# Hybrid Mamba-2 and windowed-attention layer on eight cores: one more score pair of each near step computed between the convolution blocks, and an earlier B transpose in the last tile pair

### What does this kernel compute?

```python
h = rms_norm(x, norm_in_g)
proj = jnp.einsum('bsd,de->bse', h, w_in)           # 1024 -> 5152
z, xbc, dt_raw, q, k, v, ga = jnp.split(proj, PROJ_SPLITS, axis=-1)
xbc = silu(depthwise_conv5(xbc) + conv_b)           # lax.conv_general_dilated in the source
xs, Bm, Cm = jnp.split(xbc, [D_SSM, D_SSM + SSM_GROUPS * D_STATE], axis=-1)
dt = softplus(dt_raw + dt_bias)
y = ssd_chunked(xh, dt_f, A_f, Bm, Cm) + rev(ssd_chunked(rev(xh), rev(dt_b), A_b, rev(Bm), rev(Cm)))
y = y + d_skip * xh                                 # chunks of 128, 16 heads of 64
y_ssd = rms_norm(y * silu(z), ssd_norm_g)           # in two groups
# attention: 16 heads, 4 key heads, each block of 128 queries sees 384 keys
logits = jnp.einsum('bqkgd,btkd->bkgqt', qb, kb) * scale + bias
m = jnp.maximum(jnp.max(logits, axis=-1, keepdims=True), s)
p = jnp.exp(logits - m)
denom = jnp.sum(p, axis=-1, keepdims=True) + jnp.exp(s - m)
o = jnp.einsum('bkgqt,btkd->bqkgd', p, vb) / denom
y_attn = rms_norm(o * silu(ga), attn_norm_g)
out = rms_norm(x + concat(y_ssd, y_attn) @ w_out, final_norm_g)
```

### What was edited?

In a near step the slots compute score pairs 0 to 10 instead of 0 to 11, slot 12 none, and five pairs (11 to 15) instead of four stand between the convolution blocks: pairs 11 and 12 behind the third block, 13 and 14 behind the fifth, 15 behind the sixth. VectorE takes the maxima of pairs 11 to 14 there, that of pair 15 at the end of slot 0 of the next step. ScalarE takes the exponentials of pairs 11 to 13 in slot 0 and of 14 and 15 in slot 1 of the next step. The transposes and products with V of the pairs 10 and 11 move from slot 13 and the next step's slot 1 to its slots 0 and 3, and the division of that half from slot 2 to 4. In step 32 the transpose of B for u = 1 is issued in slot 4, behind the state products that last read its buffer, and that for u = 0 stays in slot 7.

```diff
     def qslot(t, s):
         r = s if t == NS else s - 1
-        return [16 * (t - NF - 1) + r] if att(t) and 0 <= r < (16 if t == NS else 12) else []
+        return [16 * (t - NF - 1) + r] if att(t) and 0 <= r < (16 if t == NS else 11) else []
     def qconv(t):
-        return [16 * (t - NF - 1) + r for r in range(12, 16)] if att(t) and t < NS else []
+        return [16 * (t - NF - 1) + r for r in range(11, 16)] if att(t) and t < NS else []
     def pvslot(t, s):
-        return listed(t, s, 8, {4: 0, 5: 1, 6: 4, 7: 5}, {0: 7, 1: 8, 2: 10, 3: 11},
+        return listed(t, s, 8, {4: 0, 5: 3, 6: 4, 7: 5}, {0: 7, 1: 8, 2: 10, 3: 11},
     def ptslot(t, s):
-        return listed(t, s, 8, {6: 1, 7: 2}, {0: 4, 1: 6, 2: 8, 3: 10, 4: 12, 5: 13},
+        return listed(t, s, 8, {5: 0, 6: 1, 7: 2}, {0: 4, 1: 6, 2: 8, 3: 10, 4: 12},
     def oslot(t, s):
-        return listed(t, s, 4, {2: 2, 3: 6}, {0: 9, 1: 12}, {0: 11, 1: 15, 2: 18, 3: 20})
+        return listed(t, s, 4, {2: 4, 3: 6}, {0: 9, 1: 12}, {0: 11, 1: 15, 2: 18, 3: 20})
     def pslot(t, s):
-        before = [q for q in (qconv(t - 1) if att(t) else []) if (q - 12) % 16 // 2 == s]
+        qs = qconv(t - 1) if att(t) else []
+        before = {0: qs[0:3], 1: qs[3:5]}.get(s, [])
         return before + (qslot(t, s - 1) if s >= 1 else [])
...
-    def sp_Bt(c):
-        for u in (1, 0):
+    def sp_Bt(c, us=(1, 0)):
+        for u in us:
             sp.wait_ge(*freed(c, "c4"))
-            sp.wait_ge(s_st, nst(c))
+            sp.wait_ge(s_st, nst(c - 1, 0) if us == (1,) else nst(c))
             sp.dma_start_transpose(out=Bt[u][:], in_=flat(xbcT[c % 2][:, u, 8:10, :])).then_inc(s_Bt[u], 16)
...
                 if t == NS:
                     if s == 2:
                         sp_xst(NS - 1)
+                    if s == 4:
+                        sp_Bt(NS - 1, (1,))
                     if s == 7:
-                        sp_Bt(NS - 1)
+                        sp_Bt(NS - 1, (0,))
                     sp_early(10 + s)
...
             for k, b in enumerate(corder(t - 1)):
                 pe_conv(t - 1, b)
-                if k in (2, 4):
-                    for q in qs[k - 2:k]:
-                        pe_qk(q)
+                for q in {2: qs[0:2], 4: qs[2:4], 5: qs[4:5]}.get(k, []):
+                    pe_qk(q)
...
                 for H in oslot(t, s):
                     dv_o(H)
-                for q in qslot(t, s):
-                    dv_max(q)
+                if s > 0:
+                    for q in qslot(t, s):
+                        dv_max(q)
...
                     dv_dtsum(t)
+                if s == 0 and att(t):
+                    for q in qconv(t - 1)[4:5] + qslot(t, 0):
+                        dv_max(q)
                 if s == 11 and t < NF:
                     dv_dec(t)
-            for q in qconv(t):
+            for q in qconv(t)[0:4]:
                 dv_max(q)
```

### What does the profiler show before the change?

The page is one execution under the profiler, slowest core; times in us unless marked ns, Lnnn a source line. Parts: engine busy times, 40 slices in busy tenths (PEclk is TensorE's granted clock), DMA queues, the critical chain, the costliest instruction groups (busy, mean ns, idle before and its releaser), DMA issues.

```text
span 1698.2 us, 53275 instructions; the slowest of 8 cores (1679.1 to 1698.2 us)
## 1 busy us (share of the span) xinstructions
PE 1481.4 (87%) x15728; PEld 1011.1 (60%) x15728; DVE 1221.4 (72%) x2961; ACT 1167.2 (69%) x2633; POOL 661.0 (39%) x838
## 2 busy tenths in 40 slices
PE   0698888889989999999999975899999999999996
PEld 0477667777767777777777752444444444444443
DVE  2467666438867787877787765787878888788884
ACT  4476666648878888888887773566666666666664
POOL 2011100001222222222222222477777777777775
PEclk9699999999999999999999986999999999999998
DMA  8789997348988999899988799877667776677663
GB/s 231 205 207 263 249 278 171 79 94 154 188 194 192 197 191 199 202 192 197 199 201 176 156 207 217 224 180 167 175 169 188 182 175 176 167 187 180 181 168 99
DMA packets 489060, 316.62 MB, mean 186 GB/s; under 512 B 417712, under 2 KB 424208, under 8 KB 488080
## 3 DMA queue, kind: packets, MB, share of 16 engines
q1 hardware_dynamic: 488784, 313.22, 79.0%
HBM read 139.60 MB, written 72.88 MB: 125 GB/s over the span
## 4 chain that ended last, share of the span: by engine, by line
PE 50%; issue 12%; DVE 11%; ACT 9%; DMA 9%; SPq 7%; POOL 1%; DVEq 1%; ACTq 0%; POOLq 0%
PE PJ L587 16%; PE PJ L1593 8%; PE PJ L1611 7%; PE QP L749 4%; DMA xf<-x 3%; PE QP L1652 3%; SPq L471 3%; DVE Lt L1806 2%; ACT P L933 2%; PE PX L655 2%; PE QP L1639 2%; PE PX L771 2%; DMA stg<-w_in 1%; DVE LG L1183 1%; DVE CBm L1796 1%
## 5 line engine op out<-in xcount | busy, mean ns | idle before, releaser
L587 PE MATMUL PJ<-hT,w_sb 128*128 128x256 bf16 x4128 | 501.3, 277 | 23.5 <-DVE xpad L1065 9.5
L587 PEld LDWEIGHTS PJ<-hT,w_sb 128*128 128x128 bf16 x4128 | 401.7, 99 | 92.2 <-issue 33.3
L1183 DVE CUSTOM_DVE_ANT_0 LG<-QP,biasQ_sb,nsk 128x384 f32<-128x384 f32 (+1 forms) x512 | 288.7, 607 | 95.0 <-PE QP L749 90.0
L933 ACT ACTIVATE P<-LG,nm 128x384 bf16<-128x384 f32 (+1 forms) x512 | 306.1, 599 | 67.3 <-DVE nm L1183 48.9
L1593 PE MATMUL PJ<-wzg,hTc 128*128 128x512 bf16 x1024 | 244.8, 382 | 0.6 <-DMA hTc<-hTs 0.6
L1611 PE MATMUL PJ<-wo,catT 128*128 128x512 bf16 x1024 | 242.7, 381 | 0.7 <-DMA catT<-catbf 0.6
L1806 DVE SCALAR_TENSOR_TENSOR Lt<-QP,CBm 128x512 bf16<-128x512 f32 x256 | 175.5, 685 | 59.6 <-ACT QP L1715 51.4
L1593 PEld LDWEIGHTS PJ<-wzg,hTc 128*128 128x128 bf16 x1024 | 98.1, 98 | 115.6 <-issue 10.2
L1611 PEld LDWEIGHTS PJ<-wo,catT 128*128 128x128 bf16 x1024 | 98.8, 98 | 113.5 <-issue 4.0
L749 PE MATMUL QP<-KTz,QT 128*128 128x384 bf16 (+2 forms) x672 | 128.1, 300 | 37.8 <-ACT xbcT L920 31.5
L1715 ACT ACTIVATE QP<-QP 128x512 f32<-128x512 f32 x256 | 149.0, 583 | 17.0 <-PE QP L1652 16.9
(11 more groups left out here) (165 smaller groups left out, 2983.0 us busy)
## 6 DMA issues: line engine op xcount, KB each, us to landing
xf<-x SPq DMA_DIRECT2D x64, 512.0 KB, 5.7
xr<-x SPq DMA_DIRECT2D x32, 512.0 KB, 4.7
os<-ob SPq DMA_DIRECT2D x31, 512.0 KB, 3.6
oc<-os SPq DMA_DIRECT2D x31, 512.0 KB, 5.7
out<-fin SPq DMA_DIRECT2D x31, 512.0 KB, 3.4
stg<-w_in SPq DMA_DIRECT2D x24, 512.0 KB, 6.4
xbcs<-xbcT SPq DMA_DIRECT2D x32, 384.0 KB, 5.4
xbc<-xbcs SPq DMA_DIRECT2D x32, 384.0 KB, 4.2
```

Of the source, the lines that this page charges most:

```text
L587: m = pe.matmul(out[:, c * 256:(c + 1) * 256].rearrange("p (a b) -> p a b", a=2), w_sb[:, kc, col + c * 128:col + (c + 1) * 128], hT[t % 3 ...
L933: ac.activation(P4[g % 3][:, (q % 2) * 2 + par, c0:384], LG[q % 4][:, par, c0:384], AF.Exp, scale=-1.0, bias=nm[m % 2][:, h:h + 1], accum_ ...
L1183: dv.tensor_tensor_reduce(out=LG[q % 4][:, par, c0:384], in0=QK[2 * (q % 2) + par][:, c0:384], in1=biasQ[:, h, c0:384], scale=-1.0, scalar ...
```

### How long did it take before?

| | |
|---|---|
| time, median of 3 runs | 1694.93 us (1692.17 to 1696.14) |
| profiled execution | 1699.27 us, span 1698.2 us on the slowest core (1679.1 to 1698.2) |
| PE busy | 1481.4 us, 87% |
| DVE busy | 1221.4 us, 72% |
| ACT busy | 1167.2 us, 69% |
| POOL busy | 661.0 us, 39% |

### Did it help?

The kernel needs nearly the same time, 0.46% less.

The changed kernel takes 1686.93 us against 1693.76 us for the kernel before beside it (medians of 12 runs each), ratio 0.9954 with a 95% interval of 0.9933 to 0.9975. The ratio compares the fast runs alone (one run before, at 1845.48 us, and two after, at 1831.58 and 1837.65 us, had one half of the chip at a lower granted clock), and so it stands for about 7.8 us less where the two medians differ by 6.8 us. The forecast was 1682 us, in a range of 1670 to 1692.

A forecast was written before the change was run, and what follows sets the result against it. The prediction took TensorE and one handover from ScalarE to hold the near steps. A net 0.8 us times fifteen, 12 us, plus 1 us from the last step gave 13 us less: 1682 us, range 1670 to 1692.

The forecast's parts named there:

- which wait is worth something: Near steps, behind the third convolution block: TensorE's 2.10 us wait for ScalarE's table load and first eviction nearly closes.
- the pair "given back" before the next projection: Near steps, before the next step's projection: the extra score pair there gives back 0.6 us of the closed wait.
- the head of the next step: Start of the next step: five pairs of exponentials instead of four, where VectorE and TensorE already waited; 0.4 us taken off.
- the forecast's rival: Fifth pair at the step's start delays probability transposes and four-buffer LG ring, 1.5 us a step; about 1699 us; slower: 0.08.
- the last step is worth next to nothing: Last step, TensorE's 9.38 us stand for a B transpose: issued about 8 us earlier, the end hardly moves; 1 us counted.

### Why was the prediction right in direction and range, and its gain too high by two thirds?

The forecast was 13 us less: 12 us from fifteen near steps at 0.8 us each, 1 us from the last step. Measured are about 7.8 us less (ratio 0.9954, interval 0.9933 to 0.9975), and the 14 steps between the marks in steps 17 and 31 hold 8.1 us of it, 0.58 us each.

**Main cause.** TensorE's stand behind the third convolution block closes. There the next score pair waited for ScalarE to load the Silu table and evict the first block: 2.10 us a near step before, 0.47 us after. With it goes a fall of the clock: before, TensorE's granted clock fell from 1.00 to 0.50 right behind that stand in 33 of 112 near steps, and such a step took 41.81 us where the others took 40.50 us, with the same stand of 2.10 us; after, 2 steps had a fall, none of them there. Of the 0.58 us a step, about 0.34 us is an estimate of the clock's share (33 x 1.31 us before and 2 x 2.62 us after, over 112 steps), and 0.24 us is what the steps at full clock gained (40.50 to 40.26 us). With the transpose of B for the last step put back, the ratio was 0.9961 (0.9947 to 0.9976), so the gain is that of the near steps.

The stand closes from both sides. ScalarE comes to the load without pair 11's exponentials; with that half alone the stand was 0.91 us, 3 steps had a fall of the clock, and the step was 0.24 us shorter, all of it by the clock: at full clock it took 40.60 us. The time of that kernel was 0.9994 of the time before (0.9970 to 1.0017). TensorE puts pair 11's scores into the wait, which needs no evicted bank; that is the other 0.34 us.

**Step right: which wait is worth something.** The forecast read it from the waits of TensorE in the near steps alone, put what remains at 0.3 us, and 0.47 us remained. The table load came sooner because two exponentials no longer stand in front of it, as forecast, though by less: the half with the exponentials alone took 1.19 us off the stand, where the forecast had the load 1.7 us sooner.

**Step missing: the clock.** The forecast had no term for it. Without the clock's share the 14 steps would have won 3.4 us and not 8.1 us (0.24 us each, the same estimate). That the time fell well inside the range is in part luck.

On the table load, the Trainium skill, "ScalarE: Activation LUTs", section "What ACT_TABLE_LOAD costs", gives about 1283 ns and a drain of about 1380 ns, together 2.66 us for a switch. The trace has the 1283 ns (683.16 us, 1.28 us); but the first eviction starts at 684.56 us, 1.40 us behind the load's start, and ScalarE's work before the load, a copy into QT, ends at 683.14 us, as the load begins. The measurement decides: a switch costs 1.40 us here.

**Step wrong: the pair "given back" before the next projection.** The forecast took off 0.6 us because pair 15 now stands between the last block and the next K projection. That is no cost: the pair is moved from slot 12 and not added. With a fifth LG buffer and the pair in the same place, TensorE was busy for 36.56 us in a step at full clock, as before the change. The size was high too: in the kernel before, the scores of two pairs took 0.81 us (at 703.53 us), not 0.66 us for one.

**Step mis-sized: the head of the next step.** The forecast took off 0.4 us there. Measured are 1.34 us more of named waits: for XXd 0.46 us (0.58 to 1.04), for maxima 0.69 us (0.02 to 0.71), for the transposed exponentials 0.19 us (0.19 to 0.38). The ring of four LG buffers stood in the forecast's rival, at 1.5 us a step in all, but not in its sum. Pair 15's maximum writes the LG buffer that pair 11's exponentials still have to read, so VectorE takes it behind the K copy, and the scores of the new step wait for it.

The sum of the near step comes out so: 1.63 us won at the stand, less 1.34 us, plus 0.16 us of short waits that went away, plus 0.13 us less busy time, is 0.58 us. In the busy time two things meet: the falls of the clock took 0.42 us less (0.46 to 0.04 us a step), and at full clock TensorE was busy 0.28 us longer (36.56 to 36.84 us), which the fifth LG buffer takes away again; what makes it was not followed. The forecast's 0.8 us is so near to 0.58 us because its errors worked against each other: 0.6 us taken off for nothing and the clock's 0.34 us left out on one side, 0.9 us of real cost left out on the other.

**What holds the head of the step.** Not the ring of four LG buffers alone: with a fifth (its room taken from an unused output of ScalarE), the waits for maxima fell from 0.71 to 0.13 us, those for the pT transposes rose from 0.38 to 1.26 us, and the step was 40.40 us (40.31 us without it). At full clock it was 40.05 us (40.26 us without it), but 11 of 112 steps had a fall of the clock, 9 of them behind a stand for pT. The transposes of three late groups meet the step's four bulk stores, issued just ahead of them in the same queue: 3.03 us of queue time each and 6.2 us to landing, against 1.50 us and 3.9 us with the stores in slot 8. This agrees with the Trainium skill, "DMA: Bandwidth & Descriptors", section "Queues, rings and completion order": "On each SDMA engine descriptors are consumed in ring order". But the stores cost more elsewhere: in slot 8 they stand between two transposes that TensorE needs at the end of the slots, its wait for pT was 1.78 us a step, and the kernel took 1.0121 of the time before (1.0091 to 1.0151). The step grew by 1.84 us: that wait by 1.40 us, and TensorE's busy time by 0.50 us, because the granted clock fell in 32 of 112 steps, 26 times behind a stand for pT; other waits fell by 0.1 us. Whether stores spread over several slots would do better was not tried.

**Step right: the last step is worth next to nothing.** TensorE stood 9.38 us there for the B transpose, the longest stand in its stretch. The forecast counted 1 us for moving it 8 us ahead, because the queue issues there without a pause. With that move alone the ratio was 1.0018 (1.0004 to 1.0032), a loss of about 3 us and no gain of 1 us; from step 31 to the first product with w_out it took 134.1 us and not 133.5 us. The wait was handed on: TensorE's waits for B fell by 6.0 us (8.9 to 2.9), and those for the exponentials' transposes behind it in the queue rose by 4.3 us (4.3 to 8.6).

### What carries over to other kernels?

When work is moved into a wait, price it on the engine of the wait as moved and not as added, and look for the real price at the other end: here, which buffer of a ring and which place of a queue the deferred work meets in the next step. A long wait for a transfer is worth nothing by itself where the queue that issues it never rests; another transfer waits in its stead. Read the granted clock of a stretch beside its waits: here a stand of 2.10 us cost more than its length, and by the estimate above more than half of what closing it won is the clock's. To compare two traces of an eight-core program, use one interval between the same marks, on all cores; the slowest cores of two profiles differed by 17.4 us where the runs differed by about 7.8 us.

### What did the runs show of the hardware?

An issue of a DMA transpose is no fixed cost of the queue: the same 128x1536 transpose held it from 1.28 to 4.27 us between 420 and 930 us of the kernel after. In the first 5 us of a step, right behind four bulk stores, it was 3.03 us in the mean, and 1.50 us with the stores moved to slot 8. The stores alone are not all of it: the transpose right behind them in slot 8 held the queue for 1.92 us in the mean. The order of issues alone, with the same bytes, moved the near step from 40.31 to 42.15 us.

TensorE's clock fell from 2.4 to 1.2 GHz behind stands of about 2 us, and not behind each: in 33 of 112 steps behind one of 2.10 us. With that stand at 0.91 or 0.47 us the clock never fell there. With the stand moved to another place of the step (for pT, 1.9 to 3.7 us) the falls moved with it, in 26 steps.
